# Value projection: the 64 sample tokens in plain fp32 from the raw weights, as two column halves side by side in TensorE

## The edit

The sample tokens' tile leaves the three rounded products. A new tile `hs` holds their activations times the gain in plain fp32, made by one VectorE instruction. Ahead of the four remaining token tiles of each value block, `sample_part` multiplies `hs` with the raw weights: two row tiles, and for each two matmuls of 256 columns, one into the upper and one into the lower 64 partitions of PSUM bank 4. The raw buffer must now last until TensorE has read it: the loads of blocks 9 to 12 also wait for the sample part of block b-2 (`p_part`). The scaling into `vst` takes the two halves apart, and the column sum that gives the sample tokens' factor is made for both halves of the partitions. `p_part` takes the place of `d_half`, which is counted on from 4.

```diff
+    hs, c2 = place("hs", [128, KT, TS], F32, rbase + rsize - 2 * NK * 4)
...
-            columns(0, sqacc).then_inc(n_col, 1)
+            columns(0, sqacc, 4)
+            for e in range(2):
+                mm = nc.tensor.matmul(ps[64 * e:64 * e + 64, 0, 4:5], sqacc[:, TP:T], ones[:, 0:1], start=True, stop=True)
+            mm.then_inc(n_col, 1)
...
+            def sample_part(b):
+
+                for k in (2 * (b - B_V), 2 * (b - B_V) + 1):
+                    for e in range(2):
+                        at = 512 * (k % 2) + 256 * e
+                        mm = nc.tensor.matmul(ps[64 * e:64 * e + 64, 4, 0:256], hs[:, k, :], wraw[:, b % 2, at:at + 256],
+                                              start=k == 0, stop=k == 7)
+                mm.then_inc(p_part, 1)
+
+            pe.wait_ge(s_init, 2)
...
             for c in range(4):
                 b = B_V + c
                 pe.wait_ge(f_lo, b + 1)
+                sample_part(b)
                 for kk in range(2):
                     k = 2 * c + kk
-                    for tt in range(TT):
-                        a, n = 128 * tt, tok(tt)
-                        mm = product(ps[0:n, tt, :], [t[:, k, a:a + n] for t in x1],
+                    for tt in range(4):
+                        a = 128 * tt
+                        mm = product(ps[:, tt, :], [t[:, k, a:a + 128] for t in x1],
                                      [front(b, lo, 2, 512)[:, kk, :] for lo in (0, 1)], k == 0, k == 7)
...
+            v.tensor_tensor(hs[:, :, :], xs[:, :, TP:T], gains[:, G_MIX:G_MIX + KT].unsqueeze(2).to_broadcast([128, KT, TS]), ALU.mult)\
+                .then_inc(s_init, 1)
             dve.wait_ge(s_hlo, KT)
+            dve.wait_ge(s_init, 2)
             v.memset(vst[64:128, 6, :], 0.0).then_inc(s_init, 1)
...
-            for tt in range(TT):
-                n = tok(tt)
-                v.tensor_scalar(vst[0:n, tt, :], ps[0:n, tt, :], small[0:n, S_RCM + tt:S_RCM + tt + 1], None, ALU.mult)\
-                    .then_inc(s_vev, 1)
+            for tt in range(4):
+                v.tensor_scalar(vst[:, tt, :], ps[:, tt, :], small[:, S_RCM + tt:S_RCM + tt + 1], None, ALU.mult).then_inc(s_vev, 1)
+            for e in range(2):
+                a = slice(64 * e, 64 * e + 64)
+                mm = v.tensor_scalar(vst[0:64, 4, 256 * e:256 * e + 256], ps[a, 4, 0:256], small[a, S_RCM + 4:S_RCM + 5], None, ALU.mult)
+            mm.then_inc(s_vev, 1)
...
             def load(b):
 
                 need(sp, f_lo, b - 1)
+                if B_V + 2 <= b < B_V + 6:
+                    sp.wait_ge(p_part, b - B_V - 1)
```

More of the change, by code:

```diff
@@ L202, in build @@
     bias, _ = place("bias", [8, 3, NK], F32R, rbase + 2 * rsize)
+    hs, c2 = place("hs", [128, KT, TS], F32, rbase + rsize - 2 * NK * 4)
+    assert c2 <= rbase + rsize - NK * 4
     qt, _ = place("qt", [128, T], F32, sqbase)
@@ L325, in build @@
         w_vec, w_copy, t_f, x_hf, s_dsc = sem("w_vec"), sem("w_copy"), sem("t_f"), sem("x_hf"), sem("s_dsc")
-        s_y, s_yst, d_half, s_xg = sem("s_y"), sem("s_yst"), sem("d_half"), sem("s_xg")
+        s_y, s_yst, p_part, s_xg = sem("s_y"), sem("s_yst"), sem("p_part"), sem("s_xg")
         past = slice(T, NK)
@@ L1109, in _ @@
                 if half == 0:
-                    mm.then_inc(d_half, 1)
+                    mm.then_inc(p_part, 1)
             pe.wait_ge(r_sq, 16 + KT + 1)
@@ L1190, in _ @@
             act.wait_ge(s_cv, 48)
-            act.wait_ge(s_init, 2)
+            act.wait_ge(s_init, 3)
             for t in (5, 6):
@@ L2218, in _ @@
             low, high = slice(0, LAST_AT[1]), slice(LAST_AT[1], T)
-            dve.wait_ge(d_half, 1)
+            dve.wait_ge(p_part, 5)
             residual(KT - 1, KT - 1, low, ps[:, 6, 0:low.stop], lambda a: a)
@@ L2431, in _ @@
                 load(b)
-            sp.wait_ge(s_init, 2)
+            sp.wait_ge(s_init, 3)
             sp.wait_ge(s_sq, KT)
```

## What the kernel has to compute

```python
D_MODEL, SEQ, DEC_SEQ, FOX_WIDTH = 1024, 512, 64, 512

def trunk_layer(x, pos, mem_k, mem_v, past, w):
    h = rms_norm(x, g_mix)
    z = h @ w_in
    q_f, k_f, v_f, f_logit, c_q, c_kv, k_r = jnp.split(z, offs, axis=-1)
    fox_v = v_f.reshape(B, T, FOX_HEADS, FOX_HEAD_DIM)
    logf = jax.nn.log_sigmoid(f_logit + b_f)
    cum = jnp.cumsum(logf, axis=1)
    ...
    fox_o = attend(fox_q, fox_k, fox_v, ..., cum, cum)
    ...
```

## The kernel as it stood

| | before |
|---|---|
| time, median of 3 | 819.49 us |
| profiled execution, its own time | 820.14 us |
| its span | 818.1 us |
| PE busy | 799.3 us (98%) |
| DVE busy | 543.1 us (66%) |
| ACT busy | 408.2 us (50%) |
| POOL busy | 329.1 us (40%) |
| granted TensorE clock | 0.996 |

### One profiled run, no edit

One profiled execution on the slowest core, in us unless ns is written; L12 is line 12 of the kernel. 1 busy time (PEld: TensorE's weight loads), 2 busy tenths in 40 slices (PEclk: granted clock), 3 DMA queues, 4 the chain that ended last, 5 costly groups with the idle time before them and its releaser, 6 DMA issues.

```text
span 818.1 us, 15951 instructions
## 1 busy us (share of the span) xinstructions
PE 799.3 (98%) x5842; PEld 761.5 (93%) x5842; DVE 543.1 (66%) x986; ACT 408.2 (50%) x752; POOL 329.1 (40%) x242
## 2 busy tenths in 40 slices
PE   6999999899999999999999999999999999999996
PEld 6987998788887999998999999999999999999996
DVE  5344466777779747467599999988889985212213
ACT  7433565566678335464475554555554564322221
POOL 3663953373212125650564323333323346443420
PEclk9999999999999999999999999999999999999998
DMA  8333432200025333430133322332222332423103
GB/s 251 114 114 114 152 99 68 61 20 28 27 79 195 102 103 106 128 104 27 52 103 104 104 68 86 103 103 103 100 64 92 103 116 72 116 71 97 46 2 115
DMA packets 26518, 75.90 MB, mean 93 GB/s; under 512 B 2896, under 2 KB 7448, under 8 KB 26328
## 3 DMA queue, kind: packets, MB, share of 16 engines
q1 hardware_dynamic: 26176, 74.87, 28.8%
q10 hardware_dynamic: 288, 0.30, 0.1%
HBM read 68.62 MB, written 6.53 MB: 92 GB/s over the span
## 4 chain that ended last, share of the span: by engine, by line
PE 89%; DVE 4%; ACT 3%; issue 2%; DMA 1%; POOL 1%; SPq 0%; DVEq 0%; ACTq 0%
PE ps L499 27%; PE ps L500 26%; PE ps L501 26%; PE ps L658 2%; PE ps L676 2%; PE ps L926 1%; PE ps L517 1%; DMA wraw<-w_front 1%; ACT whi L1121 1%; PE ps L641 1%; POOL wlo L2241 1%; PE ps L640 1%; DVE xb L2215 1%; PE ps L911 1%; ACT probs L1121 0%
## 5 line engine op out<-in xcount | busy, mean ns | idle before, releaser
L499 PE MATMUL ps<-hhi,whi 128*128 128x288 f32 (+1 forms) x896 | 267.3, 298 | 7.0 <-DVE hlo L1609 5.8
L500 PE MATMUL ps<-hhi,wlo 128*128 128x288 f32 (+1 forms) x896 | 265.7, 297 | 0.0
L501 PE MATMUL ps<-hlo,whi 128*128 128x288 f32 x800 | 237.1, 296 | 0.0
L1121 ACT ACTIVATE whi<-wraw 128x1024 fp32r<-128x1024 f32 (+3 forms) x138 | 115.0, 839 | 133.3 <-PE ps L501 114.3
L499 PEld LDWEIGHTS ps<-hhi,whi 128*128 128x128 f32 x896 | 169.4, 189 | 8.7 <-DVE hlo L1609 5.7
L500 PEld LDWEIGHTS ps<-hhi,wlo 128*128 128x128 f32 x896 | 169.1, 189 | 0.2
L501 PEld LDWEIGHTS ps<-hlo,whi 128*128 128x128 f32 x800 | 150.9, 189 | 0.0
L2384 POOL TENSOR_TENSOR wlo<-wraw,whi 128x512 fp32r<-128x512 f32 x60 | 78.5, 1323 | 146.9 <-ACT whi L1121 146.9
L2241 POOL TENSOR_TENSOR wlo<-wraw,whi 128x256 fp32r<-128x256 f32 (+2 forms) x83 | 88.4, 1094 | 99.1 <-ACT whi L1121 99.0
L501 PE MATMUL ps<-hidlo,whi 128*128 128x288 f32 (+2 forms) x352 | 104.0, 296 | 0.0
L2398 POOL TENSOR_TENSOR wlo<-wraw,whi 128x1024 fp32r<-128x1024 f32 (+1 forms) x24 | 59.3, 2478 | 72.9 <-ACT whi L1121 72.9
(11 more groups left out here) (292 smaller groups left out, 1789.1 us busy)
## 6 DMA issues: line engine op xcount, KB each, us to landing
wraw<-w_ff SPq DMA_DIRECT2D x44, 512.0 KB, 4.0
wraw<-w_front SPq DMA_DIRECT2D x41, 512.0 KB, 3.7
wraw<-w_down SPq DMA_DIRECT2D x16, 512.0 KB, 3.6
wraw<-w_down SPq DMA_DIRECT2D x8, 384.0 KB, 3.1
wraw<-w_front SPq DMA_DIRECT2D x7, 384.0 KB, 3.4
xa<-x_t SPq DMA_DIRECT2D x8, 288.0 KB, 4.3
xs<-x_t SPq DMA_DIRECT2D x7, 288.0 KB, 6.2
out_fox_k<-kt SPq DMA_DIRECT2D x4, 288.0 KB, 2.6
```

Source lines behind the costliest of these rows:

```text
L499: nc.tensor.matmul(out, lh, rh, start=start, stop=False)
L500: nc.tensor.matmul(out, ll, rh, start=False, stop=False)
L501: return nc.tensor.matmul(out, lh, rl, start=False, stop=stop)
L1121: return nc.scalar.activation(out, src, func, **kw)
```

## Timing with the edit

The kernel now needs 0.88% more time.

The changed kernel takes 826.79 us (median of five, 825.92 to 827.69) against 819.50 us for the kernel before on the same chip (819.45 to 820.10). The ratio is 1.0088, with a 95% interval of 1.0077 to 1.0100: 7.3 us slower, outside the range of the prediction, on the side it forecast.

What follows compares the result with a forecast made beforehand. TensorE is busy 98%, but in the value projection the chain of waits through ScalarE and VectorE to tabq bounds it. Rounding late + 3.1, last block saved - 0.8, sum + 2.3 us: 821.8 us, range 820.0 to 824.5.

Steps and rivals of the forecast that it cites:

- the path and the side: Value projection: the wait runs through ScalarE's rounding, Exp, Ln, gate sums and tabq to the spread; slower by over 0.2%, chance 0.70.
- how late the rounding is: ScalarE's rounding of block 10 starts at 61.9 us instead of 58.84, 3.1 us late, moving the spread to 76.6 us.
- 2.4 us saved ahead of the spread: TensorE's saving of 0.8 us a block in the three value blocks ahead of the spread, held to be lost in waiting.
- the block behind the spread: The last of four value blocks, behind the spread at 73.50 us: at most 0.8 us saved reaches the end.
- the store of ckv: Block 12's load stands ahead of this store, for which GpSimd waits; could add up to 2 us more, outside the sum.
- The strongest way to the other side: Block 10's copy issued early enough, rounding stays at 58.84, tabq at 73.46: 818.7 us, or 816.3 with gate sums not last.

## Afterwards

### Why the prediction was right in direction and wrong in size

**The main cause.** TensorE waits 5.65 us ahead of its third spread (the one behind the third value block), for 0.26 before, because the copy of weight block 10 is issued only when TensorE has finished the sample part of block 8. ScalarE's rounding of block 10 starts 4.5 us later than before, counted from the start of the value part, and the Exp and the Ln stand behind it in ScalarE's program, the gate sums and tabq behind those in VectorE's; the third spread overwrites what tabq reads, so it waits for tabq. With this wait put alone into the kernel before, all products as they were, the kernel took 826.08 us beside 818.80, a ratio of 1.0084 for the change's 1.0088. With a raw copy of its own for block 8 in the changed kernel, so that block 10's load did not wait for TensorE, it took 819.36 us beside 818.80, a ratio of 1.0007 (0.9997 to 1.0017), with the same plain products in it.

**Right: the path and the side.** The prediction followed the chain from the new wait over rounding and gate sums to the third spread, and held that what TensorE saves ahead of the spread is lost in waiting. So it was: TensorE reached the spread at 71.6 us and started it at 77.3.

**Wrong in size: how late the rounding is.** The prediction took ScalarE's rounding of block 10 to start 3.1 us late; it was 4.5 us, counted from the start of the value part, and 4.2 in a second execution. (On the trace's own clock it is 62.67 us for 58.84, as the value part happened to start 0.66 us earlier.) Part of it is the sample part, the four plain fp32 matmuls for the sample tokens, taken at 0.6 us a block and measured at 1.01. The row read for it, from the attention, gave 4.8 us for 32 records, or 0.15 us for each; but one such plain fp32 matmul is recorded as two. The four of a block stand in the trace as x8, the attention's 64 matmuls had stood as x128, and the five of a column sum in the kernel before as x10. Per matmul of the program the row says 0.30 us, and 0.25 was measured, so the price was too low by two fifths: the change removes 5.6 us of TensorE work and adds 4 x 1.01 = 4.0, not 2.4, so it saves 1.6 us and not 3.2. The Trainium skill, "FP8 and Floating Point Precision", TensorE Precision Notes, has plain fp32 as "4 passes through PE array". That fits: a rounded matmul of 512 columns stepped by 0.234 us, so four passes of 256 columns are an estimated 0.47 us, and a pair side by side took 0.50. Two sample parts, those of blocks 7 and 8, lie ahead of the release, so this is 0.8 us of the 1.4; the copy, taken at the median of 3.7 us and measured at 4.17, is another 0.5. (Its own numbers, 2.4 us saved ahead of the spread and a spread 3.1 us late, make TensorE's idle time 5.8 us with the 0.26 of before, and not some 5; nothing in its sum hangs on that.)

**Left out: the clock.** The prediction saw TensorE idle for 5 us and gave that no price beyond the time itself. The granted clock fell from 1.00 to 0.50 in it and stayed there until nearly 81 us; the spread took 1.41 us for 0.85 and the sample part 1.93 for 1.01, 1.5 us together. In a second execution of the same kernel it was at 0.50 until past 83 us, the first rounded matmuls behind the sample part were slow as well, and the clock cost 2.6 us. With 24 useless matmuls in the gap the clock stayed at 1.00, spread and sample part took their usual time, and the kernel ran at 824.40 us beside 818.80, a ratio of 1.0069 (1.0052 to 1.0085) for 1.0088 (1.0077 to 1.0100).

**Wrong in size: the block behind the spread.** The last value block, with three rounded matmuls fewer for each of its two row tiles, was to save 0.8 us; six matmuls of 0.234 us less 1.01 are 0.4. With the late spread and the clock, the value part ends 4.45 + 1.5 - 0.4 = 5.5 us late by this sum, for 5.63 measured.

**Named, but kept out of the sum: the store of ckv.** The prediction said that block 12's load, now waiting for TensorE, stands ahead of that store, for which GpSimd waits, and could add up to 2 us. In the profiled execution 1.5 us were added behind the value part (5.63 to 7.10): the store takes 6.10 us behind the four copies issued since 80.69, for 3.7 in the kernel before, GpSimd starts on ckvlo at 88.62 us, and TensorE waits 0.57 us for block 12 and 0.62 ahead of the first scores; the other 0.3 us were not traced. With the store put ahead of that load both waits went, and the kernel took 824.59 us beside 818.80, a ratio of 1.0072 (1.0055 to 1.0089). In the second execution of the changed kernel the store took 5.0 us and added nothing, as the lower clock had held TensorE back for longer. The Trainium skill, "DMA: Bandwidth & Descriptors", Issuing engines are not separate DMA queues, says that DMAs run on the same 16 engines and interleave; here the queues were busy for 0.96 of the time from 82 to 88 us, at 350 GB/s.

The forecast was + 2.3 us. Add 1.4 for the later rounding, 0.4 for the block behind the spread, 1.5 for the clock and 1.5 for the store: 7.1 us, for 7.3 measured. That it comes so near is in part luck, as executions of one kernel lie up to 1 us from their median. The second execution has 1.1, 0.4, 2.6 and nothing: 6.4 us, for 7.0 measured. Clock and store together came to 3.0 and 2.6 us in these two traces; how that divides between them is not fixed.

**The strongest way to the other side** was that block 10's rounding keeps its place, priced at 818.7 or, with the gate sums no longer last, 816.3 us. When the raw copy of its own made it keep it, at 58.06 us, the time was 819.36 us beside 818.80: the value part ended 1.8 us early, and TensorE's two waits, 0.60 and 0.63 us, with the store of ckv still behind block 12's load, took most of it back. Only with that store put ahead of the load as well did the saving come through: 818.00 us beside 819.35, a ratio of 0.9985 (0.9975 to 0.9994).

### What to carry to other kernels

Reading a buffer one stage later, to save a conversion, ties its refill to the later reader. Price the wait where it ends: follow the refill, then everything that stands behind its consumer in program order on that engine and behind its issue in the queue's program, up to the engine that sets the end. Ask too what the waiting step needs: here tabq, for which TensorE waited, needs nothing of the gate sums that it stands behind, and putting it ahead of them is a remedy that no run tested. And when a forecast leaves the matrix engine idle for microseconds, add what the work behind the gap costs at the lower clock; when a price is read from a row, divide by the matmuls of the program, not by the records.

### What the runs showed of the hardware that was not expected

A plain fp32 matmul stands as two records, both in the sample part (four as x8, into 64 partitions) and in the column sums (five as x10, into 128); two of the former, of 256 columns, took 0.50 us side by side, for 0.234 us of one rounded matmul of 512 columns.

The clock behind an idle time of about 5 us is not the same from one execution to the next, even of one kernel. In the first profiled execution of the changed kernel TensorE was idle from 71.6 us, and the clock fell at 74 us and was back before 81; in the second it was idle from 72.1 us, and the clock fell only after 76 us and was back after 83. The kernel before with the wait alone did as the second: it fell at 77 us and was at half until nearly 84, over 6 us of work. The three lost nearly the same in all (ratios of 1.0088, 1.0086 and 1.0084), since in the first TensorE also waited 1.2 us for GpSimd and the first scores.
